# Inverting the recurrence's 64x64 blocks on 32x32 diagonal tiles of the array

## The edit

Five levels of masks on 32 columns stand in place of six on 64. The diagonal 32x32 parts of each block are put side by side (`LTc`), and the four quarters of the partitions, two heads of two halves, are 32x32 tiles on the diagonal of the array. `T2` holds the matrix and its transpose next to each other, and each level updates both by a product of its own and one add; only the first level turns by a product with the identity. The evictions to `W1` go from VectorE to ScalarE. After level 4 one last level makes the off-diagonal 32x32 part; GpSimd writes the diagonal parts and the zeros into `TT` ("corners"), and ScalarE and VectorE copy the off-diagonal part there, one head each.

```diff
...
     lev = []
-    for j in range(6):
+    s32, t32 = (p % 32)[:, None], np.arange(32)[None, :]
+    for j in range(5):
         z = 1 << j
-        lev.append((s_ // (2 * z) == t_ // (2 * z)) & (s_ // z % 2 == 0) & (t_ // z % 2 == 1))
+        lev.append((s32 // (2 * z) == t32 // (2 * z)) & (s32 // z % 2 == 0) & (t32 // z % 2 == 1))
     c["level_mask"] = np.stack(lev, 1).reshape(P, -1)
     c["eye"] = s_ == t_
+    c["eye32"] = s32 == t32
+    c["half_rows"] = np.stack([s64 < 32, s64 >= 32], 1)
...
         over = self.region("rwkv_over", temps)
-        T, TT, W1, Lm = (over(n, [P, NW, W]) for n in ("T", "TT", "W1", "Lm"))
+        T2, TT = over("T2", [P, NG, 2, GW, 32]), over("TT", [P, NW, W])
+        W1, LTc, Lm = over("W1", [P, NW, 32]), over("LTc", [P, NW, 32]), over("Lm", [P, 2, NW, 32])
         GM = over("GM", [P, NW, 2, 2 * W])
         assert over.at[0] <= tile.at[0]
...
         grp = lambda g: slice(g * GW, (g + 1) * GW)
-        inv_bank = lambda g, r=slice(0, P): (E[0][r, 1, 0:GW * W], E[1][r, 1, 0:GW * W], D[0][r, 1, 0:GW * W])[g]
-        blocks = lambda t: t.rearrange("p (i n) -> p i n", n=W)
+        GB = GW * 32
+        inv_bank = lambda g, r=slice(0, P): (E[0], E[1], D[0])[g][r, 1, :]
+        blocks = lambda t: t.rearrange("p (i n) -> p i n", n=32)
+        quarters = [slice(32 * q, 32 * q + 32) for q in range(4)]
...
-                    def by_window(g, lhs, rhs, name):
+                    def by_block(g, rows, out, lhs, rhs):
                         for i in range(GW):
-                            for r in heads:
-                                mm = pe.matmul(inv_bank(g, r)[:, i * W:(i + 1) * W], lhs(g * GW + i, r), rhs(g * GW + i, r), **whole)
-                        Qt.did(mm, name)
-
-                    def turn(j, g):
-                        by_window(g, lambda w, r: TT[r, w, :], lambda w, r: eye[r, :], f"tr{j}_{g}")
+                            for r in rows:
+                                mm = pe.matmul(out(i, r), lhs(i, r), rhs(i, r), **whole)
+                        return mm
                     At.wait(pe, f"tm{NW - 2}", p)
+                    at32 = lambda g, first: lambda i, r: inv_bank(g, r)[:, first + i * 32:first + (i + 1) * 32]
                     for g in range(NG):
                         Vt.wait(pe, f"tt0_{g}", p)
-                        turn(0, g)
-                    for j in range(1, 6):
+                        Qt.did(by_block(g, quarters, at32(g, 0), lambda i, r: T2[r, g, 1, i, :], lambda i, r: eye32[r, :]), f"tr0_{g}")
+                    for j in range(1, 5):
                         for g in range(NG):
-                            At.wait(pe, f"t{j - 1}_{g}", p)
+                            if j == 1:
+                                At.wait(pe, f"t0_{g}", p)
+                            else:
+                                Vt.wait(pe, f"tt{j - 1}_{g}", p)
                             Gt.wait(pe, f"lm{j}_{g}", p)
-                            by_window(g, lambda w, r: Lm[r, w, :], lambda w, r: T[r, w, :], f"w{j}_{g}")
+                            Qt.did(by_block(g, quarters, at32(g, 0), lambda i, r: Lm[r, j % 2, g * GW + i, :],
+                                            lambda i, r: T2[r, g, 0, i, :]), f"w{j}_{g}")
                         for g in range(NG):
-                            Vt.wait(pe, f"w{j}_{g}", p)
-                            by_window(g, lambda w, r: W1[r, w, :], lambda w, r: TT[r, w, :], f"dt{j}_{g}")
-                        for g in range(NG):
-                            Vt.wait(pe, f"tt{j}_{g}", p)
-                            if j < 5:
-                                turn(j, g)
+                            At.wait(pe, f"w{j}_{g}", p)
+                            by_block(g, quarters, at32(g, GB), lambda i, r: T2[r, g, 1, i, :], lambda i, r: W1[r, g * GW + i, :])
+                            Qt.did(by_block(g, quarters, at32(g, 2 * GB), lambda i, r: W1[r, g * GW + i, :],
+                                            lambda i, r: T2[r, g, 1, i, :]), f"dt{j}_{g}")
+                    upper, lower = quarters[0::2], quarters[1::2]
+                    for g in range(NG):
+                        Vt.wait(pe, f"tt4_{g}", p)
+                        for i in range(GW):
+                            for u, d in zip(upper, lower):
+                                mm = pe.matmul(at32(g, 0)(i, d), GM[u, g * GW + i, 0, 32:W], T2[u, g, 0, i, :], **whole)
+                        Qt.did(mm, f"w5_{g}")
+                    for g in range(NG):
+                        At.wait(pe, f"w5_{g}", p)
+                        for i in range(GW):
+                            for u, d in zip(upper, lower):
+                                mm = pe.matmul(at32(g, GB)(i, u), W1[d, g * GW + i, :], T2[d, g, 1, i, :], **whole)
+                        Qt.did(mm, f"dt5_{g}")
 
                     def both(out, lhs, rhs, start, stop):
                         for r in heads:
@@ -1791,6 +1811,9 @@
                         Qt.did(both(x_out, lambda r: AR[r, w, 0:W], lambda r: s[r, :], False, True), f"x{w}")
                         both(st_out, lambda r: TM[r, w, 1, :], lambda r: TM[r, w, 2, :], True, False)
                         filling(1)
+                        if w == 0:
+                            At.wait(pe, f"f{NG - 1}", p)
+                            Vt.wait(pe, f"f{NG - 1}", p)
                         At.wait(pe, f"xs{w}", p)
                         Qt.did(both(u_out, lambda r: TT[r, w, :], lambda r: Xs[r, :], True, True), f"u{w}")
                         if w:
@@ -1914,13 +1937,19 @@
                         At.own(act)
                         At.did(act.activation(TM[:, w].rearrange("p i n -> p (i n)"), tok_bank(w), ACT.Copy), f"tm{w}")
                     Vt.wait(act, f"gm{NW - 1}", p)
-                    for j in range(5):
+                    for g in range(NG):
+                        Qt.wait(act, f"tr0_{g}", p)
+                        At.did(act.activation(T2[:, g, 0], blocks(inv_bank(g)[:, 0:GB]), ACT.Copy), f"t0_{g}")
+                    for j in range(1, 6):
                         for g in range(NG):
-                            Qt.wait(act, f"tr{j}_{g}", p)
-                            At.own(act)
-                            At.did(act.activation(T[:, grp(g), :], blocks(inv_bank(g)), ACT.Copy), f"t{j}_{g}")
+                            Qt.wait(act, f"w{j}_{g}", p)
+                            At.did(act.activation(W1[:, grp(g), :], blocks(inv_bank(g)[:, 0:GB]), ACT.Copy), f"w{j}_{g}")
                         if j == 1:
                             next_hi(p * per)
+                    Gt.wait(act, "corners", p)
+                    for g in range(NG):
+                        Qt.wait(act, f"dt5_{g}", p)
+                        At.did(act.activation(TT[0:32, grp(g), 32:W], blocks(inv_bank(g, slice(0, 32))[:, GB:2 * GB]), ACT.Copy), f"f{g}")
                     for w in range(NW - 1):
                         Qt.wait(act, f"x{w}", p)
                         At.own(act)
...
@@ -2035,24 +2064,26 @@
                         if w % GW == GW - 1:
                             g = w // GW
                             Vt.own(dve)
-                            Vt.did(dve.tensor_tensor(TT[:, grp(g), :], GM[:, grp(g), 0, 0:W],
-                                                     lev[:, 0:1, :].to_broadcast([P, GW, W]), ALU.mult))
+                            Vt.did(dve.scalar_tensor_tensor(LTc[:, grp(g), :], GM[:, grp(g), 0, 32:W], half_rows[:, 1:2],
+                                                            GM[:, grp(g), 0, 0:32], ALU.mult, ALU.add), f"ltc{g}")
                             Vt.own(dve)
-                            Vt.did(dve.tensor_tensor(TT[:, grp(g), :], TT[:, grp(g), :],
-                                                     eye[:].unsqueeze(1).to_broadcast([P, GW, W]), ALU.add), f"tt0_{g}")
-                    for j in range(1, 6):
-                        for g in range(NG):
-                            Qt.wait(dve, f"w{j}_{g}", p)
+                            Vt.did(dve.tensor_tensor(T2[:, g, 1], LTc[:, grp(g), :], lev[:, 0:1, :].to_broadcast([P, GW, 32]), ALU.mult))
                             Vt.own(dve)
-                            Vt.did(dve.tensor_copy(W1[:, grp(g), :], blocks(inv_bank(g))), f"w{j}_{g}")
+                            Vt.did(dve.tensor_tensor(T2[:, g, 1], T2[:, g, 1], eye32[:].unsqueeze(1).to_broadcast([P, GW, 32]),
+                                                     ALU.add), f"tt0_{g}")
+                    for j in range(1, 5):
                         for g in range(NG):
                             Qt.wait(dve, f"dt{j}_{g}", p)
-                            Vt.own(dve)
-                            Vt.did(dve.tensor_tensor(TT[:, grp(g), :], TT[:, grp(g), :], blocks(inv_bank(g)), ALU.add), f"tt{j}_{g}")
+                            both_t = T2[:, g].rearrange("p k i n -> p (k i n)")
```

(40 more changed lines are left out.)

## The computation

```python
def wkv7_scan(r, w, k, v, a, b, s0):
    def step(S, inp):
        r_t, w_t, k_t, v_t, a_t, b_t = inp
        sa = jnp.einsum('bhvk,bhk->bhv', S, a_t)
        S = S * w_t[:, :, None, :] + sa[..., None] * b_t[:, :, None, :] + v_t[..., None] * k_t[:, :, None, :]
        return S, jnp.einsum('bhvk,bhk->bhv', S, r_t)
    xs = (jnp.swapaxes(r, 0, 1), jnp.swapaxes(w, 0, 1), jnp.swapaxes(k, 0, 1),
          jnp.swapaxes(v, 0, 1), jnp.swapaxes(a, 0, 1), jnp.swapaxes(b, 0, 1))
    s_final, y = lax.scan(step, s0, xs)
    return jnp.swapaxes(y, 0, 1), s_final
...
    y, s_new = wkv7_scan(rh.astype(f32), heads(decay), kh.astype(f32), vh.astype(f32),
                         -kk, kk * ah.astype(f32), wkv_state.astype(f32))
```

## Where the time went without the edit

| what | value |
|---|---|
| time, median of 3 runs | 3735.51 us (3723.26 to 3737.20) |
| the profiled execution: its own time, its span | 3735.97 us, 3734.2 us |
| PE busy | 3540.2 us (95%) |
| DVE, ACT, POOL busy | 1746.5 us (47%), 1131.1 us (30%), 295.7 us (8%) |
| PE clock from 999.9 to 1019.7 us | 1.00 of full speed |
| one product of the inversion, L1754, 64x64 by 64 columns, median | 218 ns |
| one product at L1385, 128x32 by 64 columns, median | 219 ns |
| one product at L1817, 64x64 by 8 columns, median | 199 ns |
| one add to `TT`, L2051, 192 elements | 354 ns |
| one copy to `T`, L1921, 192 elements | 331 ns |

### Its profile

One profiled execution on the slowest core, in us unless ns is written; L12 is line 12 of the kernel. 1 busy time (PEld: TensorE's weight loads), 2 busy tenths in 40 slices (PEclk: granted clock), 3 DMA queues, 4 the chain that ended last, 5 costly groups with the idle time before them and its releaser, 6 DMA issues. The chain is left out here.

```text
span 3734.2 us, 79904 instructions
## 1 busy us (share of the span) xinstructions
PE 3540.2 (95%) x32866; PEld 3356.2 (90%) x32866; DVE 1746.5 (47%) x2590; ACT 1131.1 (30%) x1760; POOL 295.7 (8%) x505
## 2 busy tenths in 40 slices
PE   7999999988899989999999999998898998999999
PEld 6999999858878789999999999987697887999998
DVE  4434434644645565434444344355454555544343
ACT  3222312342333243222332223123413333332223
POOL 0000003300122100000000000051002221000000
PEclk9999999999999999999999999999998999999999
DMA  2222233373111152222222222334721112422222
GB/s 90 77 86 84 79 109 106 114 267 125 53 40 45 27 183 85 81 85 82 79 85 77 87 76 87 108 105 155 273 80 39 42 42 73 154 79 78 86 80 80
DMA packets 525514, 352.95 MB, mean 95 GB/s; under 512 B 33378, under 2 KB 474636, under 8 KB 524530
## 3 DMA queue, kind: packets, MB, share of 16 engines
q1 hardware_dynamic: 504224, 342.85, 29.9%
q10 hardware_dynamic: 21074, 7.06, 0.8%
HBM read 321.34 MB, written 28.51 MB: 94 GB/s over the span
## 5 line engine op out<-in xcount | busy, mean ns | idle before, releaser
L641 DVE TENSOR_TENSOR wlo<-raw,whi 128x1024 fp32r<-128x1024 f32 (+1 forms) x440 | 512.9, 1166 | 1125.4 <-ACT whi L637 1125.4
L656 PE MATMUL dense<-h_hi,whi 128*128 128x288 f32 x4032 | 866.9, 297 | 14.2 <-POOL junk L628 7.0
L658 PE MATMUL dense<-h_lo,whi 128*128 128x288 f32 x4032 | 863.8, 296 | 0.0
L660 PE MATMUL dense<-h_hi,wlo 128*128 128x288 f32 x4032 | 863.7, 296 | 0.0
L637 ACT ACTIVATE whi<-raw 128x1024 fp32r<-128x1024 f32 (+1 forms) x440 | 446.6, 1015 | 1172.8 <-PE dense L660 1112.3
L656 PEld LDWEIGHTS dense<-h_hi,whi 128*128 128x128 f32 x4032 | 651.0, 189 | 17.2 <-POOL junk L628 7.8
L658 PEld LDWEIGHTS dense<-h_lo,whi 128*128 128x128 f32 x4032 | 651.0, 189 | 0.0
L660 PEld LDWEIGHTS dense<-h_hi,wlo 128*128 128x128 f32 x4032 | 650.7, 189 | 0.0
L658 PE MATMUL dense<-ffn_a_lo,whi 128*128 128x288 f32 x1408 | 301.5, 296 | 0.0
L656 PE MATMUL dense<-ffn_a_hi,whi 128*128 128x288 f32 x1408 | 301.5, 296 | 0.0
L660 PE MATMUL dense<-ffn_a_hi,wlo 128*128 128x288 f32 x1408 | 301.5, 296 | 0.0
(11 more groups left out here) (337 smaller groups left out, 4575.9 us busy)
## 6 DMA issues: line engine op xcount, KB each, us to landing
raw<-in_w_in_dram SPq DMA_DIRECT2D x124, 512.0 KB, 3.8
raw<-in_ffn_w_gate_dram SPq DMA_DIRECT2D x88, 512.0 KB, 3.8
raw<-in_ffn_w_up_dram SPq DMA_DIRECT2D x88, 512.0 KB, 3.7
page<-in_cache_v_dram SPq DMA_DIRECT2D x128, 256.0 KB, 5.6
raw<-in_ffn_w_down_dram SPq DMA_DIRECT2D x64, 384.0 KB, 3.1
page<-in_cache_k_dram SPq DMA_DIRECT2D x96, 256.0 KB
raw<-in_ffn_w_down_dram SPq DMA_DIRECT2D x64, 320.0 KB, 3.0
merge_gate<-gates_scratch SPq DMA_DIRECT2D x16, 864.0 KB, 4.9
```

The costliest lines, as they stand in the source:

```text
L641: dve.tensor_tensor(self.wlo[s][:, 0:n, :], self.raw[s][:, 0:n, :], self.whi[s][:, 0:n, :].bitcast(F32), ALU.subtract)\
L656: pe.matmul(o, w_hi, hi[:, c, t], start=(first and c == 0), stop=False)
L658: pe.matmul(o, w_hi, lo[:, c, t], start=False, stop=False)
L660: mm = pe.matmul(o, w_lo, hi[:, c, t], start=False, stop=(last and c == chunks - 1))
```

## Measured

Run time went up by 3.6%.

| | before | after |
|---|---|---|
| time, median | 3729.39 us (4 runs, 3717.87 to 3737.20) | 3857.87 us (4 runs, 3843.06 to 3890.20) |
| the profiled execution: its own time, its span | 3735.97 us, 3734.2 us | 3843.06 us, 3841.3 us |
| eight inversions, first turn to first use, summed | 169.2 us | 245.2 us |
| matmuls of one inversion | 540 | 1008 |

The ratio is 1.0358, 95% interval 1.0316 to 1.0400: slower by 3.6%, 128 us between the medians. The two profiled executions lie 107.1 us apart. Of these, 76.0 us are the inversions themselves (245.2 - 169.2). The other 31.1 us lie outside them: the walks that stand between two inversions of a layer, six of the eight, went from 361.4 to 387.2 us, 25.8 us more.

The account below looks back on a forecast made before the run. TensorE was taken to bound the kernel in the eight inversions: 1.6 us first turn, 12.5 us levels and 4.4 us end make 18.5 us instead of 21.2, saving 22 us, so 3714 us, range 3688 to 3738 us.

Parts of the forecast that it names:

- TensorE was said to bound the kernel where the change acts: While the blocks are inverted, eight times, TensorE is the busy engine; 21.2 us from first turning product to first use.
- The sum: One inversion after the change: 1.6 us first turn, 12.5 us levels, 4.4 us end, together 18.5 us instead of 21.2.
- this price of an instruction on a quarter tile: Inversion levels on 32x32 tiles: 14.5 ns an instruction; at 17 ns nearly nothing is left, at 11 ns some 45 us saved.
- the first turn: Start of each inversion, the turning products kept only in the first level: 1.6 us.
- The four levels: Full levels of an inversion: 216 x 14.5 ns = 3.13 us each, 12.5 us, against about 18.4 us for five.
- the end: After an inversion's last product: add 0.7 us, corner tiles 2.8 us, last copies 0.9 us; 4.4 us against 2.4 us before.
- strongest way to a slower end: Inversion: quarter-tile instruction still 29 ns, level 6.3 us, stretch 31 us, kernel 3814 us; slower by over 0.5%: chance 0.13.
- The evictions were to stay hidden behind the other groups: Inversion levels: evictions stay hidden behind the other groups, with no time of their own in the sum.
- GpSimd's two corner tiles: End of each inversion: GpSimd writes two corner tiles of 288 elements, some 1.4 us each, 2.8 us.
- its 22 us: Saving over the eight inversions: 2.7 us eight times is 22 us, so 3714 us.

## Review

### Why the prediction was wrong

The prediction was 3714 us, 0.6% faster than the 3735.51 us that it started from; 3857.87 us were measured, 3.6% slower than before.

**The main cause.** TensorE ran out of instructions. The inversion became 1008 matmuls with as many weight loads instead of 540, all written out in the program, and they are so short that TensorE used them up faster than they arrived: from the first pause on it stood still after every 128 matmuls, which with their weight loads fill one 16.4 KB packet of the instruction queue, and went on some 4.0 us after it had last gone on. The packets themselves are seen to come 4.0 us apart. That is 56 pauses of 101.9 us in eight inversions, and it made them 76.0 us longer (245.2 us against 169.2 us), of the 107.1 us between the profiled executions. Two runs show that this time is neither the tiles' nor the new chain's own. With 15 long products (128x128 by 512 columns, result unused, some 15.9 us of work) added to each inversion of the changed kernel the inversions grew by only 2.9 us each, the pauses fell to 18.7 us, and the kernel got faster, 3832.58 us. With the products of the lower 32-row halves left out, which brings the matmuls back to 540, all on 32x32 tiles, the pauses fell to 11.5 us.

The Trainium skill's page "Runtime: NRT & Kernel Launch", section "Instruction fetch mechanics", says that instructions come in blocks of 16 KiB, 256 of them, fetched while the one before is executed; the packet size and the 128 matmuls between pauses agree. It also calls the cost of a block's boundary mostly hidden. That holds for the inversions of the kernel before, which have no such pause, and does not hold here, with about 1.8 us a pause (101.9 / 56).

**The second cause: the clock.** The remaining 31.1 us lie outside the inversions. The granted clock fell from 1.00 to 0.50 within each inversion and stayed there into the walk, which does the same work as before but took 62.31 instead of 58.54 us in the first pass. The six walks between two inversions of a layer took 387.2 us instead of 361.4 us, 25.8 us more, although one of the six had already lost the clock before (68.3 us at 0.80). The stretch from the fourth inversion to the fifth, which holds a walk and much else, is 20.3 us longer; the parts ahead of the first and behind the last inversion are 9.1 and 6.0 us shorter, for a cause that no run shows. With the long products added the walk took 58.46 us at a clock of 1.00. The pauses are not needed for the fall: with the lower halves left out it came ahead of the first pause in six of eight inversions, and it cost more than the shorter inversions gave (3775.51 us); with empty 32x32 by 8 products put into the kernel before it fell while TensorE was busy without a break. In the changed kernel itself every fall came after the first pause of its inversion, so whether the pauses or the small products brought it down there was not separated.

**Step by step.**

- TensorE was said to bound the kernel where the change acts: right for before. After, its instruction supply does.
- The sum gave each of the 216 matmuls of a level 14.5 ns, and said that all hangs on this price of an instruction on a quarter tile: this is the step that failed. The price was even lower: 48 matmuls of the first turn fit in 0.62 us, and with 0.19 us for the length of one they start (0.62 - 0.19) / 47 = 9 ns apart at the full clock. But a price of one matmul, read where eight of them stand, does not say that a thousand can be had at that price. Supplied at 31 ns, a level took (1017.43 - 992.40) / 4 = 6.3 us where the sum had 3.13 us, from the first product of level 1 to the first of the last level. The four levels, 25 us instead of 12.5 us, are nearly the whole miss within the inversion: the first turn took 1.5 us (1.6 in the sum), the end 5.7 us with a pause of 1.5 us in it (4.4 in the sum).
- A level of 6.3 us is also what the prediction named as its strongest way to a slower end, 3814 us, if an instruction still cost the 29 ns of the half tiles. The number fits by chance: the tile does not cost it, the fetch does. And that case still lies 44 us below the measured 3858 us, since it left out the clock.
- The evictions were to stay hidden behind the other groups: nothing in the runs speaks against it. With matrix and transpose each updated by a product, but on 64x64 tiles, the inversion took 19.1 us without a pause; at the 14.5 ns of the sum no run could test it.
- GpSimd's two corner tiles were put at some 1.4 us each, 2.8 us: they took 1.0 us each, as their row of the groups of instructions after shows (16 of them, 15.9 us, 1004 ns each):

```profile
L2172 POOL TENSOR_SCALAR rwkv_over_TT<-rwkv_over_T,rwkv_half_rows 128x288 f32<-128x288 f32 x16 | 15.9, 1004 | 141.0 <-DVE rwkv_over_T L2078 141.0
```

- The clock was taken as 1.00 throughout without a word. It was 1.00 in every inversion before, on 64x64 tiles; no row of before said what it does on 32x32.
- The 3714 us that were forecast are nearly the 3714.66 us of the part on 64x64 tiles alone (ratio 0.9963, 0.9939 to 0.9986). That is chance: this part gains 16 us against the 3730.98 us of the kernel before that was measured beside it, 15.7 us of it in the inversions, and does so on 64x64 tiles, where the forecast had its 22 us from 32x32 tiles. The 32x32 tiles, with the number of instructions that they bring, are what lost it.

### What to carry to other kernels

Before splitting a product into more and smaller ones, multiply the number of instructions by the pace at which they came here, 256 in 4.0 us, and compare that with the engine's own time: this long unrolled stretch of short matmuls was bound by the larger of the two. The sign in a profile is idle time put down to "issue" inside a run of instructions without waits, at a constant count of instructions, with packets on the instruction queue at the same pace; adding work that needs few instructions tells it from slow work, because it costs little (2.9 us for 15.9 us here). And judge a stretch by the granted clock that it leaves to its successor: here eight inversions with half of their products left out took 142.1 us instead of 169.2 us and still made a slower kernel, 3775.51 us.

### What the runs showed of the hardware that was not expected

- The kernel before was already close to the supply: a level of 108 matmuls took 3.67 us, so it used 128 in 3.67 x 128 / 108 = 4.35 us, against the 4.0 us in which they came after the change.
- Matmuls of 32x32 on four different tiles of the array's diagonal started 9 ns apart at the full clock (24 in 0.21 us, from 1113.76 to 1113.97 in the changed kernel with long products), while pairs of 32x32 by 8 columns on one and the same tile took 39 ns each.
- The granted clock can fall with TensorE busy all the time: from 1.00 to 0.50 while small products ran without a gap, in the kernel before with empty products put in. The changed kernel with the lower halves left out lost it in every inversion; with nine long products added to each of them it kept the clock in seven passes and lost it in one, at a price of 23.7 us.
